# The last sixth of the adaLN modulations, summed in the spatial gate instead of in the feed-forward

## The edit

The 8 blocks of `v` 5 join the late ones. One goes after the u products of each head of the gate and before that head's mixing, into the next columns of bank 7. The final addition on VectorE after the gate reads 128 columns where it read 96. The blocks between the feed-forward's first products, their own banks and their eight additions are gone; VectorE's wait for the last of these additions becomes one for `h2_done`. As the ring is filled in the order of use, the loads of these blocks move with them.

```diff
-    late = [(v, k) for v in (2, 3, 4) for k in range(8)]
+    late = [(v, k) for v in (2, 3, 4, 5) for k in range(8)]
...
+    late_sgu = late[sum(LATE_MODS) + 16:]
...
                 b = open_bank(6 + ada_bank[0], "mod", v, k)
-                p = ps(b)
-            elif v == 5:
-                b = open_bank(None, "mod", v, k)
                 p = ps(b)
...
-            elif 2 <= v < 5:
+            elif v >= 2:
                 i.then_inc(mod_summed.h, mod_summed.up(v, k))
...
             for h in range(vb * 4, vb * 4 + 4):
                 if h > 0:
                     own_tiles("u", h)
+                mod_block(*late_sgu[h])
                 for t in range(3):
...
                 leave_at_bank(("ff1", g, hf * 16 + b_), b)
-                if g == 0 and hf == 0 and 4 <= b_ < 12:
-                    mod_block(5, b_ - 4)
...
-        E.tensor_tensor(out=modT[:, 64:160].rearrange("p (c e) -> p c e", e=2),
-                        in0=psum[:, 3584 + 64:3584 + 160].rearrange("p (c e) -> p c e", e=2),
-                        in1=lastbc(pkc("BADA", 32, 48), 2), op=ALU.add).then_inc(bk.free[7], 1)
+        E.tensor_tensor(out=modT[:, 64:192].rearrange("p (c e) -> p c e", e=2),
+                        in0=psum[:, 3584 + 64:3584 + 192].rearrange("p (c e) -> p c e", e=2),
+                        in1=lastbc(pkc("BADA", 32, 64), 2), op=ALU.add).then_inc(bk.free[7], 1)
...
-                if g == 0 and hf == 0 and k % 2 == 1 and 4 <= k // 2 < 12:
-                    mod_add(5, k // 2 - 4)
...
-                if g == 0 and hf == 0 and f == 0 and ti == 0:
-                    mb, mu = bk.of("mod", 5, 7)
-                    E.wait_ge(bk.free[mb], mu)
+                if g == 0 and hf == 0:
+                    E.wait_ge(h2_done.h, h2_done.at(1, 15, 0))
```

## The computation

```python
def _layer(x, cond, h0, n_chunks, p):
    # D_MODEL 2048, D_FF 8192; m = silu(cond) @ w_ada + b_ada, w_ada is (2048, 6 * 2048)
    shift1, scale1, gate1, shift2, scale2, gate2 = _modulation(cond, p['w_ada'], p['b_ada'])
    h = _rmsnorm(x, p['norm1_g']) * (1.0 + scale1) + shift1
    proj = h @ p['w_in']                                   # (B, L, D_IN)
    y_rg = proj[..., :D_RG]
    x_rg = proj[..., D_RG:2 * D_RG]
    uv = jax.nn.gelu(proj[..., 2 * D_RG:])
    ...
    rg_out = jax.nn.gelu(y_rg) * (hf + hb).astype(x.dtype)
    # spatial gate: per head a 128x128 mixing matrix over the positions of a chunk
    ch_out = _chunk_sgu(uv[..., :D_CH], uv[..., D_CH:], p['sgu_w'], p['sgu_b'], n_chunks)
    mix = jnp.concatenate([rg_out, ch_out], axis=-1) @ p['w_out']
    x = x + gate1 * mix
    h2 = _rmsnorm(x, p['norm2_g']) * (1.0 + scale2) + shift2
    ff = jnp.square(jax.nn.relu(h2 @ p['w_ff1'])) @ p['w_ff2']
    x = x + gate2 * ff
    return x, jnp.stack([hf_last, hb_last], axis=1)
```

## The kernel as it stood

| | |
|---|---|
| median of 3 runs | 2191.37 us (2189.16 to 2192.14) |
| profiled execution | 2189.41 us, span 2187.9 us on its slowest core, spans of the cores 2182.8 to 2187.9 us |
| PE, PEld busy | 95%, 58% |
| DVE, ACT, POOL busy | 38%, 26%, 6% |
| chain that ended last | PE 89%, DMA 4%, DVE 4%, issue 2%, ACT 2% |
| granted TensorE clock, mean by core | 0.972 to 0.976 |

### Its profile

The page is one execution under the profiler, slowest core; times in us unless marked ns, Lnnn a source line. Parts: engine busy times, 40 slices in busy tenths (PEclk is TensorE's granted clock), DMA queues, the critical chain, the costliest instruction groups (busy, mean ns, idle before and its releaser), DMA issues.

```text
span 2187.9 us, 33998 instructions; the slowest of 8 cores (2182.8 to 2187.9 us)
## 1 busy us (share of the span) xinstructions
PE 2081.1 (95%) x13648; PEld 1259.2 (58%) x13648; DVE 829.0 (38%) x1167; ACT 572.5 (26%) x849; POOL 127.0 (6%) x243
## 2 busy tenths in 40 slices
PE   6766979999999999999999999999999999999997
PEld 5643435555655565665566666556565566666654
DVE  2454987988324585321111221214321111221215
ACT  3337877877111222110001111101111000111101
POOL 0001100000000000000000000000000000000000
PEclk9876989999999999999999999999999999999998
DMA  9988776677628986996555555556895555555543
GB/s 231 248 177 148 126 125 104 114 120 136 138 44 173 217 203 120 153 173 121 107 103 97 101 106 102 97 103 126 182 219 107 106 104 97 100 107 103 96 78 116
DMA packets 52714, 285.81 MB, mean 131 GB/s; under 512 B 6096, under 2 KB 9296, under 8 KB 26192
## 3 DMA queue, kind: packets, MB, share of 16 engines
q0 software_dynamic: 34416, 224.15, 58.1%
q1 hardware_dynamic: 18144, 59.48, 8.1%
HBM read 488.85 MB, written 18.89 MB: 232 GB/s over the span
## 4 chain that ended last, share of the span: by engine, by line
PE 89%; DMA 4%; DVE 4%; issue 2%; ACT 2%; DVEq 0%; SPq 0%; ACTq 0%; POOL 0%; POOLq 0%
PE ps L413 43%; PE ps L682 30%; PE ps L649 7%; PE ps L547 4%; PE ps L476 2%; DMA xso<-x_own 2%; DMA xso<-x_oth 1%; PE ps L434 1%; PE ps L538 1%; DMA w_ada<-w_ada 1%; DVE xA L1266 1%; PE ps L464 1%; DVE hT L1032 0%; DVE rso L1029 0%; DVE oxc L1056 0%
## 5 line engine op out<-in xcount | busy, mean ns | idle before, releaser
L413 PE MATMUL ps<-h2T,w_ff 128*128 128x512 bf16 (+1 forms) x4096 | 667.9, 326 | 0.0
L682 PE MATMUL ps<-aT,w_ff 128*128 128x512 bf16 (+1 forms) x4096 | 666.4, 326 | 0.0
L682 PEld LDWEIGHTS ps<-aT,w_ff 128*128 128x128 bf16 x4096 | 400.8, 98 | 265.3 <-issue 0.6
L413 PEld LDWEIGHTS ps<-h2T,w_ff 128*128 128x128 bf16 x4096 | 400.1, 98 | 264.5
L964 ACT ACTIVATE aT<-ps 128x512 bf16<-128x512 f32 (+1 forms) x256 | 125.0, 490 | 873.4 <-DVE ps L1301 873.4
L1301 DVE TENSOR_SCALAR ps<-ps 128x512 f32<-128x512 f32 (+1 forms) x256 | 144.4, 566 | 468.8 <-PE ps L413 468.8
L1317 DVE SCALAR_TENSOR_TENSOR xA<-ps,modT,xA 128x512 f32<-128x512 f32 (+1 forms) x128 | 78.8, 616 | 545.2 <-PE ps L682 545.2
L1351 POOL DMA_DIRECT2D w_ff<-w_ff x128 | 67.5, 528 | 1237.7 <-PE ps L413 582.1
L927 ACT ACTIVATE sq<-xA 128x512 f32<-128x512 f32 (+1 forms) x90 | 47.1, 523 | 341.2 <-DVE xA L1317 271.8
L476 PE MATMUL ps<-sqo,ones 128*128 128x256 f32 x320 | 83.7, 427 | 24.7 <-ACT sqo L747 24.7
L649 PE MATMUL ps<-gy,w_out 128*128 128x256 bf16 (+1 forms) x512 | 93.6, 326 | 0.8 <-DVE modT L1217 0.8
(11 more groups left out here) (136 smaller groups left out, 1398.8 us busy)
## 6 DMA issues: line engine op xcount, KB each, us to landing
w_ff<-w_ff POOLq DMA_DIRECT2D x128, 1024.0 KB, 8.7
w_ada<-w_ada POOLq DMA_DIRECT2D x48, 1024.0 KB, 15.0
w_out<-w_out POOLq DMA_DIRECT2D x16, 1024.0 KB, 16.5
xso<-x_own SPq DMA_DIRECT2D x6, 2048.0 KB, 19.7
xso<-x_oth SPq DMA_DIRECT2D x4, 2048.0 KB, 25.0
xA<-x_res SPq DMA_DIRECT2D x16, 384.0 KB, 20.0
xB<-x_res SPq DMA_DIRECT2D x16, 384.0 KB, 56.2
x1s<-xB SPq DMA_DIRECT2D x16, 384.0 KB, 5.8
```

The lines of the kernel that those rows point to most:

```text
L413: i = E.matmul(ps(b)[:, at0:at0 + n], lhsT=lhs(c), rhs=rhs(c), start=c == 0, stop=c == 15)
L682: i = E.matmul(ps(b, n_), lhsT=w[:, k, :], rhs=aT[:, k, o_:o_ + n_], start=k == 0, stop=k == 31)
```

## Measured

Change in run time: +0.37%.

The changed kernel takes 2198.29 us (median of 8 runs, 2197.2 to 2200.51) against 2190.89 us before. The ratio is 1.0037, with a 95% interval of 1.0026 to 1.0048, so the change costs 5.7 to 10.5 us. In some executions the cores of one die, or of both, run at a lower granted clock throughout (one of the 8 of the kernel before took 2583.59 us for this); ratios and intervals compare the others alone, and rows are read from cores that it spared.

The account below looks back on a forecast made before the run. The prediction took TensorE to bound the kernel where the change acts, with moved work neutral and late weight loads causing a stall: 2191.4 + 0 + 5, about 2196 us, between 2188 and 2205.

Parts of the forecast that it names:

- its sum: Whole kernel: 2191.4 us, plus 0 for the moved work, plus 5 us of stall, about 2196 us.
- the sum is zero: Eight blocks at 0.78 us, 6.2 us, leave the feed-forward and come back in the gate on TensorE's path.
- 46 us of transfers against 38 us: Gate, from 540 to about 578 us: weight and residual loads need 46 us where 38 us are available.
- 34 us at 160 GB/s: Gate: three blocks, two u weights and one v weight not yet issued at 540 us take 34 us to load.
- 12 us for the residual rows: Same stretch of the gate: the residual's nine loads, 3.5 MB, take about 12 us.
- the 5.5 MB of the sum: Gate: forecast size of the three blocks, two u weights and one v weight wanted by about 578 us.
- a stall of 5 to 8 us: Gate, in front of the first v weight: TensorE stalls some 5 to 8 us, of which 5 is taken.

## Afterwards

### Why the prediction was right, and what its sum missed

**The main cause.** The loads of three moved blocks (3.1 MB) fall into the one stretch of the gate in which the DMA engines are already full (a share of 0.97 to 1.06 from 545 to 575 us on core 4 of the kernel before), because beside the weights nine loads of residual rows (3.5 MB) start there (issued from 548.5 to 553.5 us on that core). TensorE then waits for the first v weight of the second pass, 2.0 to 4.0 us by core, and on four cores for a u weight as well, about 1 us. With nothing but the loads of rows held back, until half of the v products of that pass were done, the kernel took 2192.07 us (ratio to before 1.0007, interval 0.9997 to 1.0018) where the change had 2198.29 us, and no core waited for a weight in the gate.

**The moved work itself is neutral, to within 1 us.** It was predicted that a block costs 0.78 us in either place and that the sum is zero. The chain shows 0.78 us for a block in the feed-forward of the kernel before and in the gate of the changed one, and with only four of the eight blocks moved, to heads behind the v products, the kernel took 2192.6 us (1.0010, interval 0.9999 to 1.0020). Between the gate's start and the feed-forward's second half a rest shows in the profiles, 0.7 us on average with the loads held back and 0.9 us with half of the blocks. Part of it is 0.4 us of gaps between mixing products; it is below what the times resolve.

**46 us of transfers against 38 us.** This was the forecast's core: weights due when the second v pass begins, 34 us at 160 GB/s, and 12 us for the residual rows. On core 4 the first of these loads is issued at 538.6 us and the last, the first v weight, lands at 581.5 us: 43 us, against 39 us until TensorE was ready at 577.8 us. The place and the balance came out; the two terms did so less well. What the two queues carried in these 43 us (queue: packets, MB written, share of the 16 engines' time; q0 has GpSimd's weights, q1 SyncE's rows):

```profile
q0 software_dynamic: 914, 5.65, 80.0%
q1 hardware_dynamic: 768, 1.74, 16.8%
```

Only 1.7 of the rows' 3.5 MB had passed when the v weight landed, and they took 7 us of the engines' time. With the rows held back the weights alone needed 36.6 us (at 165 GB/s from 565 to 575 us), so the rows added 6.2 us and not 12. The weights took 36.6 us and not 34, though the loads listed (three blocks, two u weights, one v weight) add up to 5.2 MB and not to the 5.5 MB of the sum. So the weights took 3 us more than forecast and the rows 6 us less; that the sum came out within 3 us is in part luck, as the two errors have opposite signs. The weights alone landed 1.6 us ahead of their use, which shows how thin the room is.

**The term that was missing.** The forecast was a stall of 5 to 8 us, taken as 5 as its rates were rough. The waits for weights are only 2.0 to 5.0 us by core (4.0 and 1.0 on core 4). Behind them the granted clock falls to 0.50, which is 1.2 GHz, and the v products take 43.7 to 44.6 us in place of 41.9 on seven of the eight cores: another 1.8 to 2.7 us that the sum didn't have. On core 4, 4.0 + 1.0 + 2.4 us (44.30 less 41.92) and the 0.7 us rest give the 8.1 us by which its stretch grew. The forecast of 2196 us was 2 us under the 2198.3 measured, about the size of this term. That the wait alone brings the clock down was shown in the kernel before, with a wait of 5.2 to 7.9 us put in front of these products while the DMA engines went quiet: they took 43.6 to 44.8 us, and the kernel 2199.6 us. With the residual's loads held back these products ran beside full DMA engines (share 1.01 to 1.02 on core 4) without having waited, and took 41.92 us. The Trainium skill, "TensorE: Matmul & The Clock Gate", Part 1, says that the clock has these two levels and falls when TensorE idles; the rows agree. It is not certain for each gap: core 7 waited 2.7 us, its clock stayed at 1.00, and its v products took 42.1 us.

**The rival that was a matter of the ring.** The forecast added up bytes and said nothing of when each load can be issued. The v weight takes two neighbouring units of the ring, and was issued only at 564.2 us on core 4, as no such pair was free before; so it could have been late for this alone. It wasn't: with one unit chosen otherwise it was issued at 552.6 us, took 28.7 us in place of 17.3, landed at the same time within 1 us, and the kernel stayed slow (ratio 1.0042, interval 1.0027 to 1.0057).

**What stays open.** Why the four even cores waited longer than the odd ones in the profiled execution wasn't tried. It may not be a fixed property of them: in another execution of the changed kernel core 7 took 2199.0 us and core 6 2189.0 us, though no trace shows their waits. Nor does a run tell whether the limit of 165 GB/s lies in the DMA engines or in the memory behind them.

### What to carry to other kernels

Work that costs TensorE the same in two places is not free to move if weights come with it: add up the bytes due by each deadline, with every other queue's transfers in the same stretch, and compare that with the time. While the engines were full, issuing a load 11.6 us earlier changed nothing here; take another transfer out of the stretch (here the residual rows, issued near 550 us and first used after 665 us). And price a stall of TensorE higher than its length, for the matmuls behind it may run at half the clock.

### What the runs showed of the hardware that wasn't expected

- On seven of the eight cores a wait of 2.0 to 4.0 us in a stretch without other long gaps was followed by a lower granted clock (0.50 from 580 to 585 us on core 4, where it had been 1.00), and by 1.8 to 2.7 us more in the products behind it; on core 7 a wait of 2.7 us was not. A longer wait, 5.2 to 7.9 us, cost hardly more there, 1.6 to 2.9 us.
- With loads of two queues in flight, an earlier issue only stretched the landing, from 17.3 to 28.7 us for 1024 KB; among other weights alone the same load took 11.1 us.
- The queue of the weights kept most of the engines while both had loads in flight: 79.9% of their time against 23.0% for the rows, from 564 to 581.5 us on core 4 of the changed kernel (the two shares are rough, as their sum is over 100%).
